# Twelve gather buffers instead of ten, with the norms' scales and offsets spread over the partitions by TensorE

## The chip, the cores and the metric

One core of a Trainium2 chip runs the whole program. The metric is the device time of one execution in microseconds (us). Of the engines, TensorE (PE) multiplies matrices into PSUM, VectorE (DVE) and ScalarE (ACT) do elementwise work, GpSimd (POOL) issues the gathers, and SyncE (SP) issues the other loads.

## The reference

One layer of a decoder on a stream x of 1024 tokens with 1024 channels, all in float32:

```
h = x @ w_in                     # split into the inputs of attention, retention and two gates
merged = sigmoid(gate_a) * (attn @ w_attn_branch) + sigmoid(gate_b) * (ret @ w_ret_branch)
x = layer_norm(ALPHA * x + merged @ w_out, ln_mix_gain, ln_mix_bias)
# PEER: 8 heads choose 16 of 128 x 128 single-neuron experts each, 128 experts per token
act = gelu(einsum("phkd,pd->phk", expert_down[experts], x))
y   = einsum("phk,phkd->pd", gates * act, expert_up[experts])
x = layer_norm(ALPHA * x + y, ln_ffn_gain, ln_ffn_bias)
```

Attention is a sliding window of 128 with eight heads, retention is chunkwise with four heads. Both norms run over the 1024 channels of a token, so their gain and bias are rows of 1024 numbers that are the same for every token. Tokens lie on partitions in the kernel.

## The kernel before

The 1024 tokens go in four blocks of 256, a block in two tiles of 128 tokens. Each token needs 128 experts, and down and up row of an expert are gathered together as one row of 8 KB. A tile has 128 slots; slot by slot an indirect DMA of POOL (L380) brings the row of every token, 1 MB a gather. Two slots make a group, so a block has 128 groups (64 a tile) and 256 gathers, and the whole run 1024.

The gathers land in `rows`, a ring of RING = 10 buffers, used in pairs. PLACE (L48) lays the 128 groups of a block out in rounds of five pairs; as 128 is no multiple of five, two of the 26 rounds have only four. Before POOL reuses a pair it waits until the up matmuls of the group that had it are done (`used_before`, L301, and the semaphore up_done).

A group g passes four engines. VectorE multiplies the down halves with x1 and sums (`dots`, L1126), ScalarE applies gelu and gate and makes two small diagonal matrices (`weigh`, L486 to L496), TensorE adds the up halves to `acc`, four PSUM banks, two per tile (`up`, L715), which frees the buffers.

Beside the groups of block b the engines work on two other things, each engine in an order written out by hand. The *mixer* of block b+1 is the list PARTS: projections (kv, qa, qr, kr, vr, gr, gate, query: L569 and L574), attention, retention, branches (L666), out (L679), norm (L941, L946), x1turn (transposes of x1, L689) and the search for the first tile's experts. `spread` (L322) hands the parts out over the groups by their effort, TensorE up to three parts ahead. The *tail* ranks the experts of the second tile of block b itself, at groups TAIL_AT. The first block's mixer runs ahead of all gathers up to the first experts (LEAD), the rest beside groups 0 to 30. Parts use the other four PSUM banks in turn, as USES counts them; a bank's next user waits until the last one's reader has emptied it.

When a tile's 64 groups are done, `finish` (L1081) on VectorE adds x1, takes mean and variance (L1097), the inverse root in small steps, and applies gain and bias in two operations (L1105, L1108); ScalarE then stores the tile (`store`). For tile 0 these steps stand at groups 70, 72 and 74, for tile 1 at groups 2, 3 and 4 of the next block. `publish` (L1074) copies the next block's x1 of tile 1 to its place once the old one is stored, at group 9, and ScalarE waits for it at part qa 0, as qr and kr overwrite its source. `lay` (L1071) copies x1 into the layout that the dot products read, at the last two groups of a tile.

Gain and bias of both norms lie in `par`, 4 x 1024 numbers repeated on each of the 128 partitions (16 KB of each partition's memory), loaded once by SP (L353).

## Time and profile before

| | |
|---|---|
| time, median of 3 runs | 3237.66 us (3235.24 to 3239.59) |
| the profiled execution | 3235.05 us |
| its span, first to last instruction | 3232.6 us |
| TensorE matmul busy | 2318.0 us, 72% |
| VectorE busy | 2187.4 us, 68% |
| GpSimd busy | 1165.0 us, 36% |
| ScalarE busy | 814.1 us, 25% |
| bytes moved by DMA | 1238.80 MB, 1073.81 MB of them gathers |
| chain that ended last | DMA 36%, PE 26%, DVE 21%, issue 12% |

The page gives busy time by engine, the span in 40 equal slices (about 81 us each; digits are tenths of busy time), the DMA queues, the chain of work that ended last, and the costliest groups of instructions with the idle time just before them and what ended it ("idle us <- releaser us"). L715 is line 715 of the kernel. Windows give the same busy times for stretches of the span, with the clock that TensorE was granted (PEclk, 1.00 is full), the DMA's busy share and its GB/s. An fp32 matmul of the program shows as two records.

### The profile page before, as it was taken

To read this page: it belongs to the slowest core of one execution; us is meant where nothing else is said; L and a number is where in the kernel's file an instruction comes from. 1 tells how busy PE (TensorE), PEld (TensorE's weight loads), DVE (VectorE), ACT (ScalarE), POOL (GpSimd) and SP (SyncE) were. 2 spreads that over 40 slices of the span, in tenths; PEclk is the share of its full clock that TensorE was granted. 3 is DMA by queue.
4 is the path that set the end of the run, shared out by engine and by line. 5 is a ranking of instruction groups with operands and counts; after the bars stand their busy time and mean duration, and the time that the engine had idled before them with its cause. 6 is when DMAs were issued, how large, how long until landed. Compare 5 with 4: busy or idle time off the path is not lost.

```text
span 3232.6 us, 35776 instructions
## 1 busy us (share of the span) xinstructions
PE 2318.0 (72%) x10624; PEld 1250.0 (39%) x10624; DVE 2187.4 (68%) x5292; ACT 814.1 (25%) x2961; POOL 1165.0 (36%) x1028
## 2 busy tenths in 40 slices
PE   8895657889886668787886568788778554555554
PEld 7794324465553324454443135454534100001000
DVE  1317788885478888865568778866577888765444
ACT  1101223422222233322222224322222222222222
POOL 0002433333332444433333434433333444445543
PEclk9998878999987888899888789899989777777777
DMA  4245999899999999999999999999999999999997
GB/s 184 89 159 215 416 416 390 354 390 422 421 407 402 403 415 410 402 421 421 421 414 417 395 405 420 393 415 421 421 421 415 380 419 421 422 406 421 421 422 325
DMA packets 170553, 1238.80 MB, mean 383 GB/s; under 512 B 18928, under 2 KB 19056, under 8 KB 20208
## 3 DMA queue, kind: packets, MB, share of 16 engines
q0 software_dynamic: 147456, 1073.81, 80.7%
q1 hardware_dynamic: 21744, 158.44, 12.3%
q10 hardware_dynamic: 1152, 4.19, 0.3%
q8 instruction: 87, 1.43, 0.2%
q14 instruction: 114, 0.93, 0.1%
HBM read 1232.17 MB, written 4.19 MB: 382 GB/s over the span
## 4 chain that ended last, share of the span: by engine, by line
DMA 36%; PE 26%; DVE 21%; issue 12%; ACT 3%; POOL 2%; DVEq 0%; POOLq 0%; ACTq 0%; SPq 0%
DMA rows<-rows_dram,expert 35%; PE ps L715 9%; PE ps L574 9%; DVE rows L1126 7%; POOL rows L380 2%; PE ps L569 2%; PE ps L679 2%; DVE rest L767 1%; DVE laid L1071 1%; PE ps L666 1%; ACT diag L496 1%; DMA weights<-weights_dram 1%; DVE onehot L975 1%; DVE onehot L980 1%; DVE part_e L982 1%
## 5 line engine op out<-in xcount | busy, mean ns | idle before, releaser
L380 POOL DMA_INDIRECT rows<-rows_dram,expert x1024 | 1164.8, 1138 | 2034.4 <-PE ps L715 1455.0
L1126 DVE CUSTOM_DVE_ANT_0 rows<-rows,laid 128x1024 f32<-128x1024 f32 x1024 | 1224.8, 1223 | 675.9 <-DMA rows<-rows_dram,expert 641.2
L715 PE MATMUL ps<-rows,diag 128*32 128x512 f32 x4096 | 1117.5, 745 | 752.1 <-ACT diag L496 751.9
L715 PEld LDWEIGHTS ps<-rows,diag 128*32 128x32 f32 x4096 | 211.2, 125 | 1518.6 <-ACT diag L496 1059.0
L574 PE MATMUL ps<-xT,weights 128*128 128x256 f32 x2880 | 662.1, 389 | 39.1 <-DVE ret L886 24.3
L574 PEld LDWEIGHTS ps<-xT,weights 128*128 128x128 f32 x2880 | 554.0, 195 | 194.2 <-issue 86.1
L486 ACT ACTIVATE hact<-hdot 128x2 f32<-128x2 f32 x512 | 103.9, 203 | 1960.7 <-DVE hdot L1126 1960.0
L496 ACT ACTIVATE diag<-const,hact 128x32 f32<-128x32 f32 x1024 | 272.8, 313 | 66.4 <-PE ps L715 50.3
L489 ACT ACTIVATE hact<-hact,gate 128x1 f32<-128x1 f32 x1024 | 245.6, 286 | 16.8
L569 PEld LDWEIGHTS ps<-weights,xT 128*128 128x128 f32 x1152 | 135.8, 198 | 18.7 <-issue 18.5
L569 PE MATMUL ps<-weights,xT 128*128 128x128 f32 x1152 | 138.5, 283 | 4.0 <-DVE merged L853 4.0
L679 PE MATMUL ps<-weights,merged 128*128 128x128 f32 x1024 | 123.3, 284 | 13.8 <-DVE merged L910 13.8
L679 PEld LDWEIGHTS ps<-weights,merged 128*128 128x128 f32 x1024 | 120.9, 199 | 25.7 <-issue 13.2
L1071 DVE COPY laid<-x 32x1024 f32<-32x1024 f32 x128 | 87.7, 685 | 2.3
L1126 DVE DVE_READ_ACCUMULATOR2_ANT hdot<- 128x1 f32 x1024 | 83.5, 82 | 0.0
L587 PE MATMUL ps<-kT,merged 64*128 64x256 f32 x128 | 42.6, 478 | 42.5 <-issue 16.6
L907 DVE SCALAR_TENSOR_TENSOR pick8k<-pick8k,ps 128x512 f32<-128x512 f32 x32 | 21.9, 683 | 63.5 <-PE ps L666 63.5
L666 PE MATMUL ps<-attnT,weights 128*128 128x256 f32 x256 | 63.0, 389 | 1.3 <-ACT pick8k L451 1.3
L666 PE MATMUL ps<-pick8k,weights 128*128 128x256 f32 x256 | 60.5, 379 | 0.0
L441 ACT ACTIVATE pick8k<-ps 128x512 f32<-128x512 f32 x40 | 23.5, 588 | 138.0 <-PE ps L574 97.4
L666 PEld LDWEIGHTS ps<-attnT,weights 128*128 128x128 f32 x256 | 46.6, 190 | 27.0 <-issue 21.6
L700 PE MATMUL ps<-keys,attnT 128*128 128x128 f32 x256 | 41.0, 309 | 20.6 <-ACT attnT L394 19.8
(148 smaller groups left out, 1413.1 us busy)
## 6 DMA issues: line engine op xcount, KB each, us to landing
weights<-weights_dram SPq DMA_DIRECT2D x140, 1024.0 KB, 9.1
rows<-rows_dram,expert POOLq DMA_INDIRECT x1024, 15.5
xT<-xT_dram SPq DMA_DIRECT2D x4, 1024.0 KB, 8.1
x1n<-xn_dram SPq DMA_DIRECT2D x4, 1024.0 KB, 13.4
out_dram<-x ACTq DMA_DIRECT2D x8, 512.0 KB, 8.0
par<-par_dram SPq DMA_DIRECT2D x1, 2308.0 KB, 15.1
const<-const_dram SPq DMA_DIRECT2D x1, 730.0 KB, 8.2
keys<-keys_dram SPq DMA_DIRECT2D x1, 128.0 KB, 14.9
```

Source lines behind the costliest of these rows:

```text
L380: pool.indirect_dma_start(out=rows[:, buf].rearrange("p a d -> p (a d)"), out_offset=None, in_=rows_d, in_offset=bass.IndirectOffsetOnAxis ...
L486: act.activation(hact[:, g % DEPTH, :], hdot[:, g % DEPTH, :], ACT.Gelu).then_inc(gelu_done, 1)
L489: ins = act.activation(hact[:, g % DEPTH, i:i + 1], hact[:, g % DEPTH, i:i + 1], ACT.Copy, scale=gate[:, t, s0 + i:s0 + i + 1])
L496: ins = act.activation(diag[:, g % 2, i, :], fold, ACT.Copy, scale=hact[:, g % DEPTH, i:i + 1])
L569: last = pe.matmul(o, xT[:, k, t * P:t * P + P], w[:, u, k, :], start=k == 0, stop=k == KD - 1)
L574: last = pe.matmul(bank[:, u * NT:u * NT + NT], w[:, u, k, :], xT[:, k, :], start=k == 0, stop=k == KD - 1)
L587: last = pe.matmul(bank[:, j * NT:(j + 1) * NT], qT[half, 2 * i + j, c * P:c * P + P], kT[half, c:c + 2, :].rearrange("p a n -> p (a n)"), ...
L666: last = pe.matmul(bank[:, side * NT:side * NT + NT], w[:, m % 2, side * 4 + k, :], src[:, k, :], start=k == 0, stop=k == 3)
L679: last = pe.matmul(o, merged[:, k, t * P:t * P + P], w[:, u, k, :], start=k == 0, stop=k == KD - 1)
L715: last = pe.matmul(acc[quadrant((s0 + i) % NQ), t, n * 512:n * 512 + 512], diag[:, g % 2, i, :], rows[:, buffer(g, i), 1, n * 512:n * 512 ...
L1071: ins = dve.tensor_copy(laid[quadrant(s), c, :], x1[quadrant(c), t, :])
L1126: ins = dve.tensor_tensor_reduce(rows[:, buf, 0, :], rows[:, buf, 0, :], laid[:, first + i, :], 1.0, 0.0, ALU.mult, ALU.add, hdot[:, g % D ...
```

## The change

RING becomes 12. The room comes from `par`, which loses its four norm rows. These lie now once, as 32 rows of 128 numbers, in `norms` on the first 32 partitions (the others are zeroed). A new helper, `over_all`, multiplies such a row over all partitions: the stationary operand is column `row` of the identity, repeated 128 times, the moving one is `norms`, so every partition of the output holds row `row`.

A new part `gains` in front of norm 0 fills the four mixer banks with gain and bias of the first norm (16 products); the norm operations read them from PSUM, and the banks are released after tile 1's norm. For the last norm `scale` (8 products) writes the gain over the tile's `acc` once VectorE has read it, and `shift` writes the bias over it once VectorE has applied the gain; the last operation of `finish` becomes `finish_end`. TensorE has scale at groups 72 and 3, shift at groups 76 and 5; VectorE has finish_end at groups 78 and 6. The tile's first up matmuls of the next block wait for out_ready instead of acc_read. The stores go from groups 77 and 4 to 80 and 8, publish from group 9 to 13, and ScalarE's wait for it from qa 0 to qr 0.

```diff
-RING = 10
+RING = 12
-    + [("out", n) for n in range(4)] + [("norm", 0), ("norm", 1), ("x1turn", 0), ("x1turn", 1)]
+    + [("out", n) for n in range(4)] + [("gains",), ("norm", 0), ("norm", 1), ("x1turn", 0), ("x1turn", 1)]
...
-    _n = {"scores": 2, "turn": 2, "ret_scores": 2, "ret_out": 2, "x1turn": 2, "norm": 0, "rank": 0, "pick": 0, "softmax": 0, "gates": 0, "probs": 0, "exp": 0, "deal": 0}
+    _n = {"gains": 4, "scores": 2, "turn": 2, "ret_scores": 2, "ret_out": 2, "x1turn": 2, "norm": 0, "rank": 0, "pick": 0, "softmax": 0, "gates": 0, "probs": 0, "exp": 0, "deal": 0}
...
-                        sp.dma_start(par[:, :], par_d).then_inc(par_landed, 16)
+                        sp.dma_start(par[:, :], par_d[:, 4 * D:]).then_inc(par_landed, 16)
+                        sp.dma_start(norms[quadrant(0), :], par_d[0:1, 0:4 * D].rearrange("o (k n) -> (o k) n", n=P)).then_inc(norms_landed, 16)
...
-                        if i == 0 and started(b):
-                            act.wait_ge(published, at(b, 1, 0))
...
+                        if part == ("qr", 0) and started(b):
+                            act.wait_ge(published, at(b, 1, 0))
...
-                if started(b):
-                    store(b - 1, 1)
...
+                    if g == HEAD + 3 and started(b):
+                        store(b - 1, 1)
...
-                    if g == TGROUPS + 13:
+                    if g == TGROUPS + 16:
                         store(b, 0)
...
+                    elif kind == "gains":
+                        if isinstance(b, int) and b == 0:
+                            pe.wait_ge(norms_landed, 16)
+                            pe.wait_ge(state_zeroed, 1)
+                        for i in range(4):
+                            pe.wait_ge(emptied[bank_no(*part, i)], free(b, *part, i))
+                            bank = bank_of(*part, i)
+                            for k in range(4):
+                                last = over_all(bank[:, k * P:k * P + P], MIX_NORM + 4 * bank_no(*part, i) + k)
+                            last.then_inc(bank_full, 1)
...
+            def over_all(out, row):
+
+                return pe.matmul(out, ident[:, row:row + 1].to_broadcast([P, P]), norms[:, :], start=True, stop=True, skip_group_check=True)
+
+            def scale(b, t):
+
+                pe.wait_ge(acc_read, at(b, TILES, t + 1))
+                for k in range(KD):
+                    last = over_all(acc[:, t, k * P:k * P + P], FINAL_NORM + k)
+                last.then_inc(final_spread, 1)
+
+            def shift(b, t):
+
+                pe.wait_ge(final_scaled, at(b, TILES, t + 1))
+                for k in range(KD):
+                    last = over_all(acc[:, t, k * P:k * P + P], FINAL_NORM + KD + k)
+                last.then_inc(final_spread, 1)
...
-                    pe.wait_ge(acc_read, at(b, TILES, t - 1))
+                    pe.wait_ge(out_ready, at(b, TILES, t - 1))
...
+                    if g == 3 and started(b):
+                        scale(b - 1, 1)
                     up(b, g)
...
+                    if g == HEAD and started(b):
+                        shift(b - 1, 1)
+                    elif g == TGROUPS + 8:
+                        scale(b, 0)
+                    elif g == TGROUPS + 12:
+                        shift(b, 0)
                     up(b, g - 1)
...
             up(BLOCKS - 1, GROUPS - 1)
+            scale(BLOCKS - 1, 1)
+            shift(BLOCKS - 1, 1)
...
+                        gain, bias = (ps[:, n:n + 2, :].rearrange("p a b -> p (a b)") for n in (0, 2))
+                        dve.wait_ge(bank_full, filled(b, "gains", 3))
                         dve.scalar_tensor_tensor(out=x1n[:, t, :], in0=x1n[:, t, :], scalar=mv[:, t, 0:1],
-                                                 in1=par[:, R_MG:R_MB], op0=ALU.subtract, op1=ALU.mult).then_inc(step, 1)
+                                                 in1=gain, op0=ALU.subtract, op1=ALU.mult).then_inc(step, 1)
...
-                                                 in1=par[:, R_MB:R_FG], op0=ALU.mult, op1=ALU.add).then_inc(x1_ready, 1)
+                                                 in1=bias, op0=ALU.mult, op1=ALU.add).then_inc(x1_ready, 1)
+                        if t == TILES - 1:
+                            dve.wait_ge(x1_ready, at(b, TILES, TILES))
+                            for i in range(4):
+                                dve.sem_inc(emptied[bank_no("gains", i)], 1)
...
-                dve.scalar_tensor_tensor(out=out, in0=out, scalar=fmv[:, 0:1], in1=par[:, R_FG:R_FB],
-                                         op0=ALU.subtract, op1=ALU.mult).then_inc(fin_step, 1)
-                dve.wait_ge(fin_step, count())
-                dve.scalar_tensor_tensor(out=out, in0=out, scalar=frstd[:, 0:1], in1=par[:, R_FB:R_GN],
-                                         op0=ALU.mult, op1=ALU.add).then_inc(out_ready, 1)
+                dve.wait_ge(final_spread, at(b, 2 * TILES, 2 * t + 1))
+                dve.scalar_tensor_tensor(out=out, in0=out, scalar=fmv[:, 0:1], in1=acc[:, t, :],
+                                         op0=ALU.subtract, op1=ALU.mult).then_inc(final_scaled, 1)
...
+            def finish_end(b, t):
+                out = x1[:, t, :]
+                dve.wait_ge(final_spread, at(b, 2 * TILES, 2 * t + 2))
+                dve.wait_ge(final_scaled, at(b, TILES, t + 1))
+                dve.scalar_tensor_tensor(out=out, in0=out, scalar=frstd[:, 0:1], in1=acc[:, t, :],
+                                         op0=ALU.mult, op1=ALU.add).then_inc(out_ready, 1)
...
-                    if g == MIX_START and not own:
+                    if g == HEAD + 1 and started(b):
+                        finish_end(b - 1, 1)
+                    elif g == TGROUPS + 14:
+                        finish_end(b, 0)
+                    if g == HEAD + 8 and not own:
                         publish(b)
```

## Rows read from the trace of the kernel before

**Rows 1.** The page: the span in 40 slices, and the gathers' DMA queue.

```profile
DMA  4245999899999999999999999999999999999997
GB/s 184 89 159 215 416 416 390 354 390 422 421 407 402 403 415 410 402 421 421 421 414 417 395 405 420 393 415 421 421 421 415 380 419 421 422 406 421 421 422 325
...
q0 software_dynamic: 147456, 1073.81, 80.7%
```

**Rows 2.** The page's costliest groups: count | busy, mean ns | idle before, releaser.

```profile
L380 POOL DMA_INDIRECT rows<-rows_dram,expert x1024 | 1164.8, 1138 | 2034.4 <-PE ps L715 1455.0
L1126 DVE CUSTOM_DVE_ANT_0 rows<-rows,laid 128x1024 f32<-128x1024 f32 x1024 | 1224.8, 1223 | 675.9 <-DMA rows<-rows_dram,expert 641.2
```

**Rows 3.** Windows: from:to, length, busy us of five engines, PEclk, DMA share, GB/s.

```profile
430.00:655.00 225.00, 158.28 (x732) 85.13 (x726) 196.46 (x586) 74.49 (x239) 75.22 (x70) 0.84 0.95 384
655.00:705.00 50.00, 42.95 (x279) 31.80 (x276) 42.59 (x89) 13.46 (x48) 17.36 (x14) 0.92 0.93 370
705.00:890.00 185.00, 164.50 (x868) 110.07 (x867) 96.83 (x200) 38.65 (x150) 65.47 (x60) 0.95 1.01 421
890.00:970.00 80.00, 69.93 (x328) 44.28 (x329) 57.94 (x141) 21.68 (x78) 30.26 (x27) 0.90 0.98 406
970.00:1065.00 95.00, 54.81 (x234) 26.98 (x236) 84.42 (x247) 23.75 (x85) 27.54 (x28) 0.77 0.98 397
1065.00:1210.00 145.00, 97.63 (x418) 46.25 (x416) 117.36 (x276) 39.49 (x149) 61.08 (x54) 0.84 1.00 413
1210.00:1350.00 140.00, 113.51 (x628) 64.39 (x624) 115.15 (x302) 54.26 (x174) 59.34 (x50) 0.87 1.00 407
1350.00:1800.00 450.00, 347.19 (x1608) 199.39 (x1608) 302.05 (x707) 107.03 (x408) 168.75 (x152) 0.88 1.01 418
1800.00:1880.00 80.00, 50.92 (x210) 25.21 (x208) 57.56 (x116) 16.58 (x69) 33.13 (x26) 0.83 0.97 391
1880.00:2030.00 150.00, 112.45 (x534) 59.67 (x532) 123.76 (x329) 52.09 (x178) 63.29 (x54) 0.87 1.00 414
2030.00:2130.00 100.00, 75.08 (x410) 42.17 (x411) 80.50 (x219) 34.53 (x114) 37.88 (x34) 0.85 0.99 392
2450.00:2560.00 110.00, 72.27 (x286) 31.51 (x288) 96.43 (x268) 29.73 (x110) 39.82 (x37) 0.81 0.96 389
2880.00:2920.00 40.00, 20.99 (x64) 3.96 (x64) 29.65 (x49) 9.73 (x40) 20.53 (x16) 0.74 0.96 387
```

**Rows 4.** VectorE's waits (total, times, longest) in 430:655, 705:890 and 970:1065.

```profile
DVE rows L1126 <- DMA rows<-rows_dram,expert: 3.8, 3, 1.4
DVE rows L1126 <- DMA rows<-rows_dram,expert: 85.4, 48, 3.6
DVE rows L1126 <- DMA rows<-rows_dram,expert: 1.1, 1, 1.1
```

**Rows 5.** Timeline of POOL from 900 us: start, length, instruction, idle before it.

```profile
903.28 1.89 POOL L380 DMA_INDIRECT rows<-rows_dram,expert  x1 [14.04 <-PE ps L715]
```

**Rows 6.** The chain that ended last, 214 to 256 us: start, length, what.

```profile
214.66 28.84 PE ps L679 x256
...
248.99 1.29 DVE x1n L941
...
254.17 1.98 PE ps L689 x8
```

**Rows 7.** The same chain at its end, 3221 to 3233 us.

```profile
3221.72 1.23 DVE x L1092
...
3226.97 1.30 DVE x L1105
...
3228.29 1.28 DVE x L1108
```

**Rows 8.** Timelines of TensorE and VectorE around 1117 us, groups 5 and 6.

```profile
1110.80 7.07 PE L574 MATMUL ps<-xT,weights 128*128 128x256 f32 x32
...
1118.55 1.22 DVE L1126 CUSTOM_DVE_ANT_0 rows<-rows,laid 128x1024 f32<-128x1024 f32 x1
```

More of the change, by code:

```diff
@@ L124 @@
 C_IDENT, C_DIST, C_RMASK, C_QDEC, C_KDEC, C_IOTA, C_FOLD, C_END = np.cumsum([0, P, 2 * P, RH * P, RH * P, RH, TOPK, Q]).tolist()
-R_MG, R_MB, R_FG, R_FB, R_GN, R_SINK, R_END = np.cumsum([0, D, D, D, D, RH * P, AH]).tolist()
+R_GN, R_SINK, R_END = np.cumsum([0, RH * P, AH]).tolist()
+MIX_NORM, FINAL_NORM = 0, 2 * KD
 def log_gammas():
@@ L171, in build @@
         par = sb("par", [P, R_END])
+        norms = sb("norms", [P, P])
         keys = sb("keys", [P, 2, NK])
@@ L237, in build @@
         const_landed, par_landed, keys_landed = sem("const_landed"), sem("par_landed"), sem("keys_landed")
+        norms_landed, final_spread, final_scaled = sem("norms_landed"), sem("final_spread"), sem("final_scaled")
         landed = [sem(f"weights_landed{b}") for b in range(WRING)]
@@ L1104, in finish @@
                 yield
-                dve.scalar_tensor_tensor(out=out, in0=out, scalar=fmv[:, 0:1], in1=par[:, R_FG:R_FB],
-                                         op0=ALU.subtract, op1=ALU.mult).then_inc(fin_step, 1)
-                dve.wait_ge(fin_step, count())
-                dve.scalar_tensor_tensor(out=out, in0=out, scalar=frstd[:, 0:1], in1=par[:, R_FB:R_GN],
-                                         op0=ALU.mult, op1=ALU.add).then_inc(out_ready, 1)
+                dve.wait_ge(final_spread, at(b, 2 * TILES, 2 * t + 1))
+                dve.scalar_tensor_tensor(out=out, in0=out, scalar=fmv[:, 0:1], in1=acc[:, t, :],
+                                         op0=ALU.subtract, op1=ALU.mult).then_inc(final_scaled, 1)
                 assert n == FIN_STEPS
                 yield
-            MIX_STEPS, TAIL_STEPS, FIN_STEPS, FIRST_STEPS = 192, 117, 15, 203
+            def finish_end(b, t):
[4 more added lines that the diff above has]
+                                         op0=ALU.mult, op1=ALU.add).then_inc(out_ready, 1)
+            MIX_STEPS, TAIL_STEPS, FIN_STEPS, FIRST_STEPS = 192, 117, 14, 203
             def dots(b, g):
@@ L1175, in _ @@
             dve.memset(v[:, 2, :], 0.0)
+            for n in range(1, NQ):
+                dve.memset(norms[quadrant(n), :], 0.0)
             dve.memset(state[:, :], 0.0).then_inc(state_zeroed, 1)
@@ L1189, in _ @@
                 pass
+            finish_end(BLOCKS - 1, 1)
 def kernel(**inputs):
```

## The prediction

> **What bounds the kernel now.** I read the page's 40 slices first. From the fifth slice on, nearly every one moves 416 to 422 GB/s and keeps the 16 DMA engines 90% busy or more, while the few others fall to between 354 and 407 [rows 1]. So the kernel is bound by gathering rows, with holes in it. One gather moves 1073.81 MB / 1024 = 1.049 MB [rows 1], which at 421 GB/s is 2.49 us. No slice of some length goes above 422, so a hole is the only thing that more gathers in flight can give back.
>
> Next I asked for the costliest groups. The issuer of the gathers sat idle 1455 us until TensorE's up matmuls (L715) had emptied a buffer; VectorE's dot products (L1126) sat idle 641 us until rows landed [rows 2]. In a steady stretch both waits are healthy: the ring is full of gathers in flight. They have to be told apart by stretch.
>
> So I cut the span where the GB/s changes, and took as shortfall of a stretch its length times (421 - GB/s)/421 [rows 3]. From 705 to 890 us there is none, though TensorE is busy 164.5 of 185 us. The other rows give, in order: 19.8 (430 to 655), 6.1, 2.9 (890 to 970), 5.4, 2.8, 4.7, 3.2, 5.7, 2.5, 6.9, 8.4 and 3.2 us, 71.5 us in all. Stretches not shown add some 2 us and are left out.
>
> The last view says whose fault a hole is: in 430 to 655 us the dot products waited for rows only 3.8 us, in 970 to 1065 us 1.1 us, but 85.4 us in the steady stretch [rows 4]. In the holes the rows lie landed and the engines are late (mixer of the next block, ranking of the second tile, laying x1 out); the ten buffers are then all landed or in use, and the DMA starves.
>
> **The change, part by part.** *Two more buffers.* While the engines are late, a deeper ring doesn't make them faster. It only lets the DMA run two gathers further ahead, 2 x 2.49 = 5.0 us, once for each stretch in which the engines don't catch up; the lead becomes time when the DMA bounds again. So a stretch gives back its shortfall, but 5.0 us at most. Six stretches are above that (430, 655, 970, 1800, 2030, 2450): 6 x 5.0 = 29.9. The five others that count are 2.8 + 4.7 + 3.2 + 2.5 + 3.2 = 16.3.
>
> The stretch from 890 counts nothing, and this is where I chose to follow PLACE. 128 groups in rounds of six need 22 rounds, four of them short (groups 30 to 34, 59 to 63, 94 to 98, 123 to 127). After a short round a buffer is still reused five groups on: groups 64 to 68 and 0 to 4 (four before at 64 to 67 and 0 to 3, so they gain), but also 35 to 39 and 99 to 103, which had five already. The hole after 890 stands behind the issue at 903.28 us, which waited 14.04 us [rows 5]. Two issues make a group and this is the 201st, so it is group 100, and its distance stays five. (A hole at group 35 lies in the capped stretch anyway.) Sum of the gain: 29.9 + 16.3 = 46.2 us, with 71.5 as the upper bound and zero as the lower.
>
> At this point a rule speaks against all of it. The trace shows 421 GB/s held for 185 us [rows 3]. The Trainium skill (DMA: Bandwidth & Descriptors, section Where 436 GB/s comes from) says that for transfers from HBM to SBUF the HBM side binds, at about 358 GB/s per core. By that rule stretches of 384 to 407 would be no holes and the ring worth nothing (a rival below); the trace disagrees.
>
> *Matmuls that spread the rows.* An fp32 128x128x128 product is two records. 256 such records ran in 28.84 us when TensorE had nothing but them, 0.113 us each; eight took 1.98 us, 0.247 each, after an idle stretch [rows 6]. Each block gets 16 products for the first norm and 2 x 16 for the last, 96 records: 10.8 us by the one, 23.7 us by the other. Most of them fall into 705 to 890 and its like, where 20.5 us are free [rows 3]; DMA hides them, so nothing in the sum. If that cover is gone, up to 24 us a block are the price.
>
> *The start*, before the first gather, is a chain without cover. The 16 spreading products (32 records, 3.6 us) follow the last out product at 243.5 and run beside the variance and the root; VectorE's first norm operation starts only at 248.99 [rows 6], so they cost nothing (up to 7.9 - 5.5 = 2.4 us at the slower rate). But the banks of the spread gains come free only after the second tile's norm, so x1turn of tile 0, which ran beside that norm, moves behind it: 1.98 us on the path.
>
> *The end*: scale (16 records) runs beside the statistics and the root, between 3222.95 and 3226.97 us [rows 7], 4.0 us against at most 3.95: covered. Shift cannot start before the product with the gain and nothing lies beside it: 1.8 to 3.9 us. I take 3.9, since TensorE has idled before it. The two norm operations take an operand in PSUM instead of SBUF; the one that has it today takes 1.23 us against 1.30 and 1.28 [rows 7], so nothing, or 0.1 us of gain.
>
> *New waits.* VectorE's second norm step (finish_end) waits for shift, and TensorE is in order. At group 5 of a block the projections kv and qa 0 stand ahead of shift; they ended at 1117.87 us, shift would end 1.8 us later at 1119.7, and the dot products of group 6, before which nothing waits, ended at 1119.77 [rows 8]. Covered, barely. Shift itself waits for VectorE's first norm step, one group earlier in the order; the up matmuls of group 4 and the projections' successors queue behind it. Gains waits for the drain of out 3 with the up matmuls of group 83 behind it, a delay of a dot pair at most (2.5 us), and x1turn of tile 0 waits for the second norm with group 87 behind it; from 705 to 890 DMA has slack for that. Price zero, with a bound of 7 us per wait, one projection (7.07) [rows 8]. Unless TensorE's lag is that long, the store, now three groups later, and the copy of x1's second tile, four groups later on VectorE, land before anyone asks: five groups of 5.0 us lie between the store and that copy, as before, and the wait of ScalarE for the copy moves from qa 0 to qr 0, five groups on. SP's queue carries a smaller par and one DMA more, once, ahead of keys, whose use is hundreds of us off: nothing.
>
> **Sum**: 3235.05 (the profiled execution: span 3232.6 and 2.45 around it) - 46.2 + 2.0 + 3.9 = 3194.7 us. The median of the runs is 2.6 us above the profiled one: 3197 us.
>
> **Rivals.** (1) *Everything returns*: the stretches I call one are several, with catching up in between; for it speaks that 430 to 655 has several separate holes, against it its 3.8 us of waiting. 3237.7 - 71.5 + 5.9 = 3172. (2) *Part is eaten*: some of the new waits fall into the stretches where the engines are late. Three or four uncovered projections of 7 us take 21 to 28 us: 3218 to 3225. (3) *The holes are not the ring's*: the DMA is slower there by itself (mixed loads, or the page's limit), nothing comes back and the fixed 5.9 us remain: 3244, within 0.2%. Against it: 421 also where weights stream (705 to 890) [rows 3]. By the rule quoted above it would be this one; it has a hundredth of the chance. (4) *Slower*: VectorE is held at the new waits by TensorE's in-order queue, one projection each time. Beside the start and the end, counted above, there are ten places (seven shifts, three gains), each worth 7.1 us if uncovered; gain less fixed costs is 40.3 us, so it turns slower by 0.2% from seven of them on, and ten give 3197 + 71 = 3268. For it speaks the cover of 0.1 us at group 6 [rows 8], against it that of the ten only the three at groups 3 to 6 lie where the engines are late (as from 1800 to 1880) [rows 3].
>
> **How the numbers follow.** Forecast (3185 to 3210) 0.64; everything returns (down to 3166) 0.10; part eaten (3210 to 3231) 0.12; not the ring's 0.08; slower 0.06. A measurement of this kernel tells about 0.2%, 6.5 us, from no change. Faster: 0.64 + 0.10 + 0.12 = 0.86; within: 0.08; slower: 0.06. The range runs from full return, 3172, to the forecast with 25 us eaten, 3222; it leaves out the last two cases and the ends of two others, under 2 in 10.
>
> **What would show it.** In the profile after: 430 to 655 still without waits of VectorE for rows, its GB/s up by 5.0/225, some 8 to 9; stretches like 1065 to 1350 at 421; the hole at group 100 still there; the first gather 2 us later; the last two norm operations 3 to 4 us apart instead of none. I am wrong if holes grow at groups 5 to 8 or 76 to 90 (new waits), if VectorE's waits for the spread rows add up to more than a few us, or if the holes of 430 to 655 close altogether.

## The result and the profile after

Twelve buffers are 0.27% faster: 3228.13 us median of 14 runs against 3236.03 of 14 runs of the kernel before, ratio 0.9973 (0.9966 to 0.998). That is 8 us, where 40 were forecast, and outside the range of 3172 to 3222. The profiled execution has a span of 3227.2 us, 5.4 less than before.

The page of the changed kernel, the lines that answer to [rows 1, 2], the new line of the spreading products (L723), and the gathers' time from issue to landing:

```profile
DMA  4245999999999999999999999999999999999996
GB/s 151 87 168 203 421 419 405 375 375 417 421 404 421 402 421 408 419 421 421 421 412 421 405 396 408 406 421 421 421 408 418 395 421 422 410 415 421 422 421 285
...
L385 POOL DMA_INDIRECT rows<-rows_dram,expert x1024 | 1157.9, 1131 | 2026.7 <-PE ps L748 1447.4
L1179 DVE CUSTOM_DVE_ANT_0 rows<-rows,laid 128x1024 f32<-128x1024 f32 x1024 | 1223.6, 1223 | 634.3 <-DMA rows<-rows_dram,expert 600.4
...
L723 PE MATMUL ps<-norms,const 128*128 128x128 f32 x384 | 53.0, 297 | 20.2 <-DVE x1n L962 10.9
...
rows<-rows_dram,expert POOLq DMA_INDIRECT x1024, 19.7
```

The full slices still move 419 to 422 GB/s, and the slices with holes are still there, though some have moved. The issuer waits for TensorE's up matmuls 1447 us (before: 1455), VectorE for rows 600 (641). The spreading products are busy 53.0 us in the whole run.

The windows of [rows 3] again, of the changed kernel (the same columns; TensorE, its weight loads, VectorE, ScalarE, GpSimd):

```profile
430.00:655.00 225.00, 160.49 (x732) 85.41 (x732) 195.77 (x584) 75.77 (x244) 74.60 (x72) 0.82 0.98 397
655.00:705.00 50.00, 42.51 (x259) 29.08 (x258) 41.94 (x89) 12.38 (x45) 15.04 (x14) 0.86 0.89 346
705.00:890.00 185.00, 170.57 (x957) 119.61 (x955) 99.66 (x204) 39.77 (x155) 64.37 (x58) 0.98 1.01 420
970.00:1065.00 95.00, 56.48 (x244) 28.58 (x244) 85.01 (x249) 24.31 (x88) 29.45 (x28) 0.79 1.00 415
1065.00:1210.00 145.00, 104.94 (x469) 53.07 (x466) 119.86 (x282) 41.12 (x155) 67.99 (x58) 0.86 1.00 414
1210.00:1350.00 140.00, 107.38 (x602) 60.40 (x601) 115.18 (x316) 53.27 (x170) 56.41 (x48) 0.88 1.00 413
1800.00:1880.00 80.00, 55.67 (x260) 29.09 (x256) 61.17 (x139) 16.31 (x67) 31.31 (x27) 0.84 0.95 380
2030.00:2130.00 100.00, 76.37 (x449) 46.32 (x446) 83.41 (x228) 35.52 (x119) 44.94 (x40) 0.87 0.99 409
```

430 to 655 gained 13 GB/s, but the next 50 us lost 24 (346 against 370), 1800 to 1880 lost 11, and 1065 to 1350 stands at 414 and 413, not at 421. Where the time went is read best from the dot products themselves: the 62nd, 318th, 574th and 830th are the second ones of group 30 of blocks 0 to 3, the 2nd and the last begin and end the row. Before:

```profile
300.50 1.23 DVE L1126 CUSTOM_DVE_ANT_0 rows<-rows,laid 128x1024 f32<-128x1024 f32 x1 [1.12 <-DMA rows<-rows_dram,expert]
...
469.23 1.22 DVE L1126 CUSTOM_DVE_ANT_0 rows<-rows,laid 128x1024 f32<-128x1024 f32 x1
...
1258.43 1.22 DVE L1126 CUSTOM_DVE_ANT_0 rows<-rows,laid 128x1024 f32<-128x1024 f32 x1
...
2008.88 1.22 DVE L1126 CUSTOM_DVE_ANT_0 rows<-rows,laid 128x1024 f32<-128x1024 f32 x1
...
2730.34 1.22 DVE L1126 CUSTOM_DVE_ANT_0 rows<-rows,laid 128x1024 f32<-128x1024 f32 x1
...
3216.22 1.23 DVE L1126 CUSTOM_DVE_ANT_0 rows<-rows,laid 128x1024 f32<-128x1024 f32 x1 [1.12 <-DMA rows<-rows_dram,expert]
```

The changed kernel:

```profile
303.05 1.26 DVE L1179 CUSTOM_DVE_ANT_0 rows<-rows,laid 128x1024 f32<-128x1024 f32 x1 [2.35 <-DMA rows<-rows_dram,expert]
...
471.63 1.22 DVE L1179 CUSTOM_DVE_ANT_0 rows<-rows,laid 128x1024 f32<-128x1024 f32 x1
...
1253.88 1.22 DVE L1179 CUSTOM_DVE_ANT_0 rows<-rows,laid 128x1024 f32<-128x1024 f32 x1
...
2003.84 1.22 DVE L1179 CUSTOM_DVE_ANT_0 rows<-rows,laid 128x1024 f32<-128x1024 f32 x1
...
2719.99 1.22 DVE L1179 CUSTOM_DVE_ANT_0 rows<-rows,laid 128x1024 f32<-128x1024 f32 x1
...
3206.50 1.22 DVE L1179 CUSTOM_DVE_ANT_0 rows<-rows,laid 128x1024 f32<-128x1024 f32 x1 [1.12 <-DMA rows<-rows_dram,expert]
```

The differences between neighbours are the five stretches of the table further down. From the first to the last dot product it takes 2903.5 us instead of 2915.7, so the gathers' part won 12.3 us, 7.1 of them before group 30 of block 1. The start took 2.6 back (the second dot product begins at 303.05 instead of 300.50; the first gather is 1.4 us later, 293.69 against 292.26), and the end 4.3: from the last dot product to the end of the span it takes 20.7 us instead of 16.4. 12.3 - 2.6 - 4.3 = 5.4. The start's part will turn out to be scatter, not the change's. The end, from the chain that ended last (start, length, what):

```profile
3217.94 1.29 DVE x L1155
3219.23 0.04 issue
3219.27 3.52 PE ps L723 x16
3222.80 0.02 issue
3222.82 1.28 DVE x L1164
```

The shift stands uncovered between the two norm operations, as foretold.

### The profile page after: what moved, and what is told of

Same layout as the page of the kernel before. It is cut to its first block, busy times and chain, and to the rows that moved or that the text cites. A ratio compares the mean times of both kernels' runs of the same rounds, so it can differ in the third digit from the quotient of the medians.

```text
span 3227.2 us, 36587 instructions
## 1 busy us (share of the span) xinstructions
PE 2345.2 (73%) x11008; PEld 1293.8 (40%) x11008; DVE 2185.3 (68%) x5295; ACT 813.8 (25%) x2961; POOL 1158.1 (36%) x1028
## 4 chain that ended last, share of the span: by engine, by line
DMA 33%; PE 29%; DVE 21%; issue 10%; ACT 3%; POOL 2%; DVEq 0%; POOLq 0%; ACTq 0%; SPq 0%
DMA rows<-rows_dram,expert 33%; PE ps L579 11%; PE ps L748 9%; DVE rows L1179 7%; PE ps L684 3%; PE ps L574 3%; POOL rows L385 2%; PE ps L671 2%; DVE laid L1120 1%; DVE rest L810 1%; DVE onehot L1024 1%; DVE onehot L1029 1%; DVE part_e L1031 1%; ACT diag L501 1%; DVE expert L1112 1%
## 5 line engine op out<-in xcount | busy, mean ns | idle before, releaser
L748 PE MATMUL ps<-rows,diag 128*32 128x512 f32 x4096 | 1097.3, 737 | 701.5 <-ACT diag L501 701.2
L579 PE MATMUL ps<-xT,weights 128*128 128x256 f32 x2880 | 664.2, 390 | 36.8 <-DVE ret L929 23.1
L574 PE MATMUL ps<-weights,xT 128*128 128x128 f32 x1152 | 134.7, 278 | 0.0
L723 PE MATMUL ps<-norms,const 128*128 128x128 f32 x384 | 53.0, 297 | 20.2 <-DVE x1n L962 10.9
L723 PEld LDWEIGHTS ps<-norms,const 128*128 128x128 f32 x384 | 49.7, 207 | 31.9 <-DVE x1n L962 11.3
L671 PE MATMUL ps<-pick8k,weights 128*128 128x256 f32 x256 | 60.5, 379 | 0.0
## 6 DMA issues: line engine op xcount, KB each, us to landing
rows<-rows_dram,expert POOLq DMA_INDIRECT x1024, 19.7
```

What stands on the lines that cost most here:

```text
L574: last = pe.matmul(o, xT[:, k, t * P:t * P + P], w[:, u, k, :], start=k == 0, stop=k == KD - 1)
L579: last = pe.matmul(bank[:, u * NT:u * NT + NT], w[:, u, k, :], xT[:, k, :], start=k == 0, stop=k == KD - 1)
L671: last = pe.matmul(bank[:, side * NT:side * NT + NT], w[:, m % 2, side * 4 + k, :], src[:, k, :], start=k == 0, stop=k == 3)
L723: return pe.matmul(out, ident[:, row:row + 1].to_broadcast([P, P]), norms[:, :], start=True, stop=True, skip_group_check=True)
L748: last = pe.matmul(acc[quadrant((s0 + i) % NQ), t, n * 512:n * 512 + 512], diag[:, g % 2, i, :], rows[:, buffer(g, i), 1, n * 512:n * 512 ...
```

## Experiments

Theory A: the lead of two gathers is cashed only where VectorE's waits for rows alone hold the groups back, once or twice, not in each stretch. Theory B: the ring gives its 46 us and the new products and waits eat 30 of them. The table has all runs; the stretches are worked out from the same six dot products as above (start to group 30 of block 0, then to group 30 of blocks 1, 2, 3, then to the last).

| kernel | median us | ratio to before (95%) | to 0.30 | to 1.30 | to 2.30 | to 3.30 | to last |
|---|---|---|---|---|---|---|---|
| before | 3236.03 | | 168.7 | 789.2 | 750.5 | 721.5 | 485.9 |
| changed | 3228.13 | 0.9973 (0.9966 to 0.998) | 168.6 | 782.3 | 750.0 | 716.1 | 486.5 |
| ring_only | 3217.71 | 0.9946 (0.9932 to 0.9959) | 168.0 | 776.9 | 748.5 | 717.3 | 486.0 |
| spread_only | 3245.16 | 1.0030 (1.0018 to 1.0042) | 168.6 | 790.9 | 752.9 | 720.0 | 487.1 |
| rounds_steady | 3227.16 | 0.9970 (0.9959 to 0.998) | 168.9 | 780.3 | 750.1 | 718.7 | 486.0 |
| ring8 | 3334.35 | 1.0299 (1.0284 to 1.0315) | 180.1 | 819.9 | 775.7 | 748.1 | 491.6 |
| gains_free | 3225.21 | 0.9959 (0.9945 to 0.9973) | 168.0 | 782.0 | 751.0 | 717.7 | 486.2 |
| early_rows | 3222.13 | 0.9953 (0.9939 to 0.9967) | 169.5 | 780.3 | 749.8 | 717.6 | 486.2 |
| lag_mid | 3248.99 | 1.0031 (1.0019 to 1.0044) | 169.4 | 800.2 | 751.2 | 718.3 | 485.9 |
| lag_steady | 3231.78 | 0.9983 (0.9973 to 0.9993) | 169.0 | 783.0 | 751.0 | 718.1 | 486.2 |
| lag_late | 3258.22 | 1.0069 (1.0050 to 1.0087) | 168.2 | 794.1 | 753.4 | 729.2 | 486.3 |
| twice_mid | 3266.22 | 1.0067 (1.0044 to 1.009) | 168.6 | 797.7 | 761.1 | 727.9 | 486.5 |
| twice_late | 3238.54 | 0.9992 (0.9980 to 1.0003) | 169.2 | 787.6 | 750.8 | 718.1 | 486.1 |
| up_first | 3283.98 | 1.0143 (1.0126 to 1.0159) | 188.7 | 792.0 | 761.1 | 731.6 | 486.3 |
| ring_only_up_first | 3278.22 | 1.0128 (1.0112 to 1.0144) | 189.8 | 789.5 | 761.0 | 730.4 | 486.1 |
| before_up_first | 3309.01 | 1.0225 (1.0210 to 1.0239) | 190.0 | 798.4 | 774.7 | 742.0 | 486.1 |
| deep_edges | 3226.34 | 0.9968 (0.9956 to 0.998) | 167.6 | 782.4 | 749.8 | 719.6 | 486.1 |
| deep_mid | 3221.35 | 0.9953 (0.9938 to 0.9968) | 169.5 | 777.2 | 748.9 | 719.6 | 486.0 |
| up_mid | 3218.85 | 0.9947 (0.9934 to 0.9961) | 169.0 | 777.3 | 750.0 | 717.2 | 486.2 |

Each ratio is to runs of the kernel before on the same chip; its medians there lay between 3236.2 and 3240.9 us, so small differences between rows of different groups of runs are read from the ratios. The stretches come from one profiled execution each. gains_free and early_rows are the same program up to group 95 of the last block, and their stretches differ by up to 1.7 us: a difference of that size in one stretch tells nothing.

**The two halves of the change.** ring_only is the kernel before with

```diff
-RING = 10
+RING = 12
...
+        flat = sb("flat", [P, 2])
...
-                                                 in1=par[:, R_MG:R_MB], op0=ALU.subtract, op1=ALU.mult).then_inc(step, 1)
+                                                 in1=flat[:, 0:1].to_broadcast([P, D]), op0=ALU.subtract, op1=ALU.mult).then_inc(step, 1)
```

> The kernel before with RING = 12 and nothing else: the norms read a column of ones and a column of zeros in place of gain and bias (so gains and biases are left out), which makes the room; no product that spreads, no new wait, no moved store. Theory A (the lead of two gathers is cashed once or twice, not in each stretch): about 11 us under the kernel before, 3225 (3218 to 3230). Theory B (the ring gives the 46 us of the forecast and the new products and waits take some 30 of them back): 3190 (3185 to 3200).

spread_only is the changed kernel with RING = 10.

> The changed kernel with RING = 10: the products, the new waits and the moved steps without the deeper ring. Theory A: the fixed costs that the two traces show, 1.4 us at the start and 4.3 at the end, 3242 (3238 to 3246). Theory B: these and 30 us of new waits, 3272 (3262 to 3280).

The ring alone gives 19.5 us (3217.71 against 3237.24 in the same runs), the rest alone costs 7.9 (17.5 and 9.7 by the ratios); together 11.6 less, and the whole change showed 8. So the halves add up to within 4 us, and theory B falls: the new products and waits ate 8 to 10 us, not 30. The ring itself gives less than half of the 46. It isn't quite theory A's 11 either. Its five stretches against those of before: 0.8, 12.3, 2.0, 4.2 and -0.1 us; the one from group 30 of block 0 to group 30 of block 1 gives two thirds, and the two behind it 6. Its records:

```profile
301.40 1.23 DVE L1127 CUSTOM_DVE_ANT_0 rows<-rows,laid 128x1024 f32<-128x1024 f32 x1 [2.21 <-DMA rows<-rows_dram,expert]
...
1246.27 1.22 DVE L1127 CUSTOM_DVE_ANT_0 rows<-rows,laid 128x1024 f32<-128x1024 f32 x1
...
1994.73 1.22 DVE L1127 CUSTOM_DVE_ANT_0 rows<-rows,laid 128x1024 f32<-128x1024 f32 x1
...
3198.00 1.23 DVE L1127 CUSTOM_DVE_ANT_0 rows<-rows,laid 128x1024 f32<-128x1024 f32 x1 [1.12 <-DMA rows<-rows_dram,expert]
```

Within the second stretch 8.5 us come between groups 60 and 72 of block 0. The second dot products of these two groups, before and in ring_only, 76.5 and 68.0 us apart:

```profile
655.97 1.23 DVE L1126 CUSTOM_DVE_ANT_0 rows<-rows,laid 128x1024 f32<-128x1024 f32 x1 [0.60 <-DMA rows<-rows_dram,expert]
...
732.43 1.24 DVE L1126 CUSTOM_DVE_ANT_0 rows<-rows,laid 128x1024 f32<-128x1024 f32 x1 [1.15 <-DMA rows<-rows_dram,expert]
...
655.83 1.22 DVE L1127 CUSTOM_DVE_ANT_0 rows<-rows,laid 128x1024 f32<-128x1024 f32 x1
...
723.79 1.22 DVE L1127 CUSTOM_DVE_ANT_0 rows<-rows,laid 128x1024 f32<-128x1024 f32 x1
```

Here stands the kernel before's short round: at groups 64 to 67, and at 0 to 3 of the later blocks, it reuses a buffer four groups on, ring_only five. So a part of the gain can be that of this distance and not that of two more gathers in flight; ten buffers with the short rounds elsewhere were not run.

**The depth below, and where the short rounds stand.** ring8 is the kernel before with RING = 8.

> The kernel before with RING = 8. Theory A (a lead is worth less the deeper the ring already is): the step from 8 to 10 costs several times the 11 us of the step from 10 to 12, 3265 to 3290. Theory B (each stretch gives 5 us per pair of buffers): 46 to 60 us, 3282 to 3296, the same as the step from 10 to 12 gives without the new products.

8 to 10 is worth 97 us, 10 to 12 19.5: five times less for the same step (with eight, a buffer is reused four groups on everywhere, without short rounds). Both theories were too low for the first. rounds_steady keeps RING = 12 and moves the short rounds:

```diff
-PLACE = [j for r in range(_ROUNDS) for j in range(RING // PAIR - ((r + 1) * _SHORT // _ROUNDS > r * _SHORT // _ROUNDS))]
+PLACE = [j for r in range(_ROUNDS) for j in range(RING // PAIR - (12 <= r < 12 + _SHORT))]
```

> The changed kernel with the four rounds of five pairs put together at groups 72 to 91, where VectorE waits for rows in every block, so that a buffer is reused five groups on at groups 77 to 96 and six groups on everywhere else. Theory A with the short rounds as what takes the lead away: the holes right behind groups 35, 64, 99 and 0 add up to 27 us by the windows of the changed kernel; 10 to 20 us come back, 3208 to 3218. If the short rounds only happen to stand there: within 3 us of 3228. Theory B says nothing of them: within 3 us of 3228.

Nothing: 3227.16. The page shows why. Slices of 81 us, GB/s:

```profile
GB/s 150 88 168 204 421 421 409 367 379 404 419 421 420 406 421 421 411 422 421 400 422 421 420 384 418 397 418 421 410 411 421 396 421 422 421 422 416 422 421 282
```

The slice with the hole at group 100 (the 12th) is full now, 421 instead of 404, but the 10th and the 20th have new holes, 404 and 400 instead of 417 and 421. In windows of 5 us from 290 us on, all that lie under 408 GB/s add up, by length x (421 - GB/s)/421, to 76.7 us before, 62.2 in the changed kernel and 60.5 here. Moving the short rounds closed the hole at group 100 and opened others of about the same sum.

**A part one group early.** The new part gains counts an effort of one in the hand-out, and so shifts others: gr 0 of the first block's mixer comes at group 61 instead of 62. VectorE's waits from 640 to 740 us in the changed kernel:

```profile
DVE merged L891 <- ACT pick8k L446: 6.8, 1, 6.8
DVE pick8k L950 <- PE ps L671: 4.8, 2, 2.8
```

gains_free gives the part no effort:

```diff
+    ("branch", "ret_out", "norm"), 3) | {("gains",): 0} | ...
```

> The changed kernel with the effort of the part gains set to zero, so that every part of the mixer is handed out at the group at which the kernel before had it (with an effort of one, gr 0 of the first block comes at group 61 instead of 62 on VectorE, and seven others move by one group too). Theory C (the new part's place in the hand-out, not its products, cost 6 us in block 0, where VectorE waited 6.8 us for ScalarE at group 61): 3222 (3219 to 3225), and the step at group 61 falls from 10.6 to under 4 us. Rival (the new products and waits themselves cost what the changed kernel lacks against the ring alone): 3226 to 3230.

That wait is gone; in the same window VectorE waits for rows instead:

```profile
DVE rows L1179 <- DMA rows<-rows_dram,expert: 11.2, 9, 3.3
```

From group 60 to 72 of block 0 it takes 69.5 us instead of 75.3, the 5.8 us that were expected. But at group 30 of block 1 only 0.2 of them are left (782.0 against 782.3), or 2.0 in early_rows below, the same program up to there; the median fell by 2.9, and the intervals of the ratios overlap. Theory C is right on the spot and not in the sum: most of the time won in the middle of a block was lost again by group 30 of the next.

early_rows adds to gains_free that TensorE spreads the last tile's rows at group 96 of the last block into the mixer's four banks, idle by then, and that the last two norm operations read them there.

```diff
+                    elif g == TGROUPS + 32 and not mix:
+                        last_rows(b)
...
-            scale(BLOCKS - 1, 1)
-            shift(BLOCKS - 1, 1)
```

> As gains_free, and the last tile's gain and bias are spread at group 96 of the last block into the four banks that the mixer no longer needs, so that nothing is spread behind the last up matmuls. If the 4.3 us that the trace shows at the end are the uncovered shift: 4 us under gains_free, 3218 (3214 to 3221). If they are something else: the same as gains_free.

3.1 us less in the medians, whose intervals overlap; the trace shows the step itself. The end of its VectorE timeline has the two operations 1.4 us apart, without a product between them:

```profile
3217.70 1.28 DVE L1168 SCALAR_TENSOR_TENSOR x<-x,fmv,ps 128x1024 f32<-128x1024 f32 x1
3219.10 1.28 DVE L1177 SCALAR_TENSOR_TENSOR x<-x,frstd,ps 128x1024 f32<-128x1024 f32 x1
```

**Which engine sets the pace, and where.** Three kernels add work to VectorE behind the dot products of 24 groups, in lag_mid:

```diff
+                    if 32 <= g < 56:
+                        for n in range(4):
...
+                            dve.memset(lag[:, :], 0.0).then_inc(lagged, 1)
```

> The changed kernel with four small memsets of VectorE, some 0.7 to 1 us, behind the dot products of groups 32 to 55 of each block: 17 to 24 us a block. Theory A (these groups are paced by the engines in blocks 0 to 2, whatever the depth of the ring): 12 to 24 us in block 0, half of it or more in blocks 1 and 2, nothing in block 3, which has no mixer: 35 to 65 us more, 3263 to 3293. Theory D (the holes there come from buffers alone, the engines have time to spare): at most 10 us more, under 3238.

> The same memsets behind the dot products of groups 72 to 95, where VectorE waits for rows in every block. Theory A: DMA hides them, 0 to 8 us more, 3228 to 3236. If VectorE bounds everywhere and the waits for rows are only jitter: 50 us or more.

> The changed kernel with the four memsets (0.94 us a group, 22.6 us a block) behind the dot products of groups 100 to 123. Theory F (the engines set the pace at the end of blocks 0 to 2): 12 to 22 us in each of them, nothing in block 3, 36 to 68 us more, 3264 to 3296. If the ends of the blocks are no such place: 3 to 25 us more, 3231 to 3253.

What was added, in lag_mid (count | busy, mean ns | idle before): 90.4 us, 22.6 a block.

```profile
L1215 DVE MEMSET lag<- 128x128 f32 x384 | 63.4, 165 | 27.0
```

By the table's stretches against the changed kernel, lag_mid costs 18.0 us in block 0, 1.2 and 2.2 in blocks 1 and 2 and nothing in block 3; lag_steady 0.7, 1.0 and 2.0; lag_late 11.9, 3.4 and 13.1. So VectorE sets the pace in the middle of block 0, as theory A had it, and at the ends of blocks 0 and 2, which is theory F for two ends of three; hardly in the middle of blocks 1 and 2, where theory A had expected half of what was added. The table's cut at group 30 hides that lost time can come back. By the dot products lag_late falls 13.8 us behind between groups 96 and 124 of block 1 too, and has 9.4 of them back at group 10 of block 2; lag_mid falls 6.2 behind from group 30 to 50 of block 1 and has 5.1 back at group 72.

Two kernels load TensorE instead: twice_mid runs the products of vr and gr twice, twice_late those of queries 2 to 5.

```diff
+                                    for _ in range(1 if isinstance(b, int) and b == 0 or kind == "kv" else 2):
```

> The changed kernel with the four projections vr and gr computed twice over for blocks 1 to 3 (the second pass overwrites the first with the same numbers): 4 times 7 to 8 us of TensorE, some 30 us, at groups 52 to 63 of block 0 and 30 to 44 of blocks 1 and 2. Theory G (in blocks 1 and 2 it is TensorE's lateness with the up matmuls, not VectorE and not the depth, that leaves the holes): 15 to 30 us in each of blocks 0, 1 and 2, 45 to 90 us in all, 3273 to 3318. If TensorE has time to spare in the middle of blocks 1 and 2 as VectorE had: 15 to 30 us from block 0 alone, 3243 to 3258.

> The changed kernel with four of the eight query projections (2 to 5) computed twice over for blocks 1 to 3: 4 times 7 us of TensorE, 28 us, at groups 103 to 110 of block 0 and 98 to 107 of blocks 1 and 2. Theory F (the engines set the pace at the end of a block): 12 to 28 us in each of the three, 3264 to 3312. If only VectorE does: under 12 us in each, 3228 to 3260.

The line of vr and gr in twice_mid has 85.8 us more than its 134.7 in the changed kernel, 28.6 a block:

```profile
L575 PE MATMUL ps<-weights,xT 128*128 128x128 f32 x1920 | 220.5, 277 | 0.0
```

It costs 15.4, 11.1 and 11.8 us in the three blocks with a mixer, 39 to 54% of what was added, where VectorE's work cost 5 and 10% in blocks 1 and 2 (1.2 and 2.2 of 22.6). So in the middle of blocks 1 and 2 the gathers feel TensorE's projections and hardly VectorE's work; theory G gets a part of it. The two loads differ in density as well, 28.6 us within 12 to 15 groups against 22.6 spread over 24, and how much of the difference is the engine and how much the density was not tested. At the ends 26.8 us a block (744.7 against 664.2 us on the line that the queries share with other projections) cost 5.3, 0.8 and 2.0: there TensorE counts little, though this load is as dense.

**The order of TensorE.** up_first sets the up matmuls ahead of the mixer's parts in each group.

```diff
+                    up(b, g - 1)
                     if own and g <= FOLLOW_END:
...
-                    up(b, g - 1)
```

> The changed kernel with TensorE's order turned in each group: the up matmuls of group g - 1 first, then the mixer parts handed out at g (before, the parts stand ahead of the up matmuls). Theory E (the rings' depth is eaten by the time from the dot products to the end of the up matmuls, 12.0 us in the mean in the changed kernel, 20 to 29 us in groups 60 to 100 of block 0, because projections stand ahead of them): the mean falls by 3 us or more, most of the remaining 62 us of holes close, 3190 to 3212. Theory A (the engines' own pace, whatever the order): the parts come later by what the up matmuls came earlier, 3222 to 3240.

> The ring alone (ones and zeros for gain and bias) with the same turned order. Theory E: 10 to 25 us under ring_only's 3217.7, 3193 to 3208. Theory A: 3212 to 3230.

> The kernel before, ten buffers, with the same turned order. Theory E: a buffer is free some 3 us earlier, which is worth about as much as one buffer more (2.5 us a gather), so 10 to 20 us under the kernel before, 3216 to 3227. Theory A: 3230 to 3245.

All three are slower, by 56 us than the changed kernel, 61 than ring_only and 72 than the kernel before, and theory E falls twice over: the time from the start of a group's first dot product to the end of its up matmuls hardly moved (before_up_first 8.5 us against 8.8 before, up_first 8.6 against 9.3 in the changed kernel, where the expectation says 12.0; means over the 512 groups of the trace), and the parts came later, which is presumably what cost the time. By the dot products up_first loses 20.1 us in groups 0 to 30 of block 0 and 8.4, 12.9 and 21.2 us in groups 100 to 127 of blocks 0 to 2; it wins 6.9, 6.4 and 7.1 us in their groups 50 to 100. In this order, with TensorE's parts later, the ring is worth 31 us (3309.01 to 3278.22).

**Where the depth counts, and whether a gain lasts.** Theory F: a lead lasts only to the next place where the engines set the pace. deep_edges and deep_mid are ring_only with

```diff
+PLACE = [j for n in [6] * 4 + [5] * 16 + [6] * 4 for j in range(n)]
...
+PLACE = [j for n in [5] * 8 + [6] * 8 + [5] * 8 for j in range(n)]
```

> The ring alone (ones and zeros for gain and bias) with twelve buffers, but used five pairs deep at groups 30 to 103 of each block and six deep only from 104 to 127 and 0 to 29. Theory F (a lead lasts only to the next place where the engines set the pace, and the blocks' ends are such places; there it counts): ring_only gained 5 us around the end of block 0 and some 6 around the ends of blocks 1 and 2, so 9 to 13 us under the kernel before, 3224 to 3228. If the depth counts in the middle of the blocks: under 5 us, 3232 to 3237.

> The same with six pairs only at groups 46 to 87 and five elsewhere. Theory F: what ring_only gained at groups 60 to 84 of block 0, 6 to 8 us, and nothing in blocks 1 and 2, since VectorE there made up 21 us of added work without loss: 3229 to 3231. The forecast's rule (each stretch gives back up to 5.0 us): the stretches of groups 46 to 87 in blocks 0, 1 and 2 give 5 + 4 + 5 us, 3222 to 3224.

10.2 us from the edges, 15.2 from the middle, 19.5 from both: by the medians 5.9 us of the two are the same time (8, give or take 8, by the ratios). That would fit theory F, what one place gives another no longer can. But both kernels also lack the reuse distance of four, as none of their rounds is short, and this they share: between groups 60 and 72 of block 0 deep_edges, only five deep there, gains 3.9 us (deep_mid 11.1). So the common time isn't shown to be a lead handed on. deep_mid has the size of the forecast's rule (14) and not its places: 12.0 us in block 0 (rule: 5), 1.6 and 1.9 in blocks 1 and 2 (rule: 9). Theory F had its places and half of the size, and the size of deep_edges.

up_mid is early_rows with up_first's order at groups 50 to 99 alone (MID, LATE = 50, 100).

> early_rows with TensorE's turned order (up matmuls first) at groups 50 to 99 only; up_first won 7 us in block 0 and 6 to 7 in blocks 1 and 2 there and lost 56 in all at groups 0 to 49 and 100 to 127. If these gains last: some 20 us under early_rows, 3200 to 3206. Theory F (the end of the block takes a lead away): 0 to 8 us under it, 3214 to 3223.

3.3 us under early_rows, again with intervals that overlap. In groups 50 to 100 it wins 1.6, 1.8 and 1.8 us, not 6 to 7, and in blocks 1 and 2 nothing of it is left at group 104: what up_first won there it had lost before. up_mid is the fastest kernel here that leaves nothing out, 0.53% under the kernel before (0.39 to 0.66), where the changed kernel is 0.27% under it.

## Why the prediction was right and wrong

**What bounds.** Held. 705 to 890 us moved 420 GB/s, ring8 lost 97 us, and the 12th slice rose from 404 to 421 GB/s when the short rounds moved. So the holes depend on when buffers come free, not on a DMA that is slower there by itself, and rival 3 (3244) is out. The Trainium skill (HBM Reference, section Specifications (TRN2)) puts a core that streams alone at about 425 GB/s and gives 358 as the share when both cores of a pair stream; the 421 of this one core agrees with the first.

**The gain of 46.2 us: this step failed.** It said that two more gathers are worth "5.0 us, once for each stretch in which the engines don't catch up", and counted eleven stretches. The ring alone gave 19.1 us between the first and the last dot product:

| until group 30 of block | counted | the ring alone |
|---|---|---|
| 1 (stretches 430, 655, 970, 1065) | 17.8 | 13.1 |
| 2 (1210, 1350, 1800, 1880) | 15.4 | 2.0 |
| 3 (2030, 2450) | 10.0 | 4.2 |
| to the end (2880) | 3.2 | -0.1 |

In block 0 the cap of 5.0 us for each stretch came near: 430 to 705 us was counted with 10 us and gave 8.7 (groups 30 to 72), though the distance of four fell away there too. What was wrong is to take the stretches of blocks 1 and 2 as independent incomes: they gave 6 us of 25. Their holes are mostly 1 to 5 us each and stand close together, and holes closed at one place came back at others: rounds_steady moved holes and kept their sum, and of the 5.8 us that gains_free won 0.2 to 2.0 were left at group 30 of the next block. That the same happened to the ring's lead in blocks 1 and 2 is argued from these two, not shown. The stretch to group 30 of block 2 takes 748.5 to 753.4 us in every kernel of the table with ten or twelve buffers that leaves TensorE's order and the projections in the middle alone. The Trainium skill (Perfetto Trace Analysis, section Optimization Strategy) says that consistent bubbles on the engine that should be saturated can mean too few buffers. From 8 to 10 it is so here (97 us), from 10 to 12 much less (19.5), so the bubbles alone didn't tell what more buffers are worth.

**Fixed costs.** The end was put at 3.9 us, and 3.52 stood between the norm operations (4.3 to the end of the span): right in kind and nearly in size. The start was put at 2.0 us and the first gather came 1.4 later, but that is luck. The chain at the start, changed, then before ([rows 6] has the rest):

```profile
216.22 28.84 PE ps L684 x256
...
255.51 3.66 PE ps L704 x16
...
260.05 7.14 PE ps L579 x32
...
293.69 1.07 POOL rows L385
...
257.03 8.75 PE ps L574 x32
...
292.26 1.07 POOL rows L380
```

The out products, ahead of the first spreading product, already began 1.56 us later (216.22 against 214.66). That is scatter: they begin at 214.5 to 216.6 us in the kernels with the spreading and at 214.6 to 216.2 in those without. From them to the first gather it takes 77.47 us against 77.60. x1turn did move behind the norm as foretold, 3.66 us instead of 1.98, but the projection behind it took 7.14 instead of 8.75. So the start's term measured nothing. The change without the ring cost 7.9 us where 5.9 were counted; the end has about half of it, the rest lies beside the gathers.

**New waits at price zero.** Held on the whole: VectorE waited for spread rows 7.1 us in all, 3.6 of them at the end. But one of the signs of being wrong did show: a hole grew while groups 6 to 9 of block 2 passed VectorE (1860 to 1880 us, 321 GB/s against 410 before, 4.75 us), where VectorE had waited 2.1 us for the spread bias at group 6; spread_only has it as well (345). Its stretch is no longer than before, 750.0 us. Nothing was said of the hand-out: the effort of the new part moved gr 0, with 6.8 us of waiting on the spot and 2.9 in the medians, within their scatter.

**The order of the rounds.** The hole at group 100 is still there, as foretold: its issue came at 901.39 us. That the distance explains it holds (rounds_steady closed it); closing it gained nothing, as others opened.

**Rivals.** Rival 2 (part is eaten, 3218 to 3225) came nearest in time, but by new waits at 7 us each, which didn't come. Rivals 1 (3172) and 4 (3268) are out. The range missed because every case inside it started from the 46.2 us.

**What stays open.** Why the stretch to group 30 of block 2 keeps its 748 to 753 us whether the ring is ten or twelve deep. Projections share in them (twice_mid), but no kernel with shorter or finer projections was tried. Which of block 0's 13 us belong to the lead and which to the reuse distance of four at groups 0 to 3 and 64 to 67 isn't told apart either; the 3.9 us of deep_edges at groups 60 to 72 point to some of it, and ten buffers without that distance would tell.

## What to carry to other kernels

A lead in a ring is a state, not an income: two more buffers gave 13 us around one block and 6 in the two behind it, and time won at one place was mostly lost again further on. So holes of one trace must not be added up as gains. Ask for each stretch which engine paces it by adding a known load there; 22.6 us of VectorE cost 18.0 us in one block and 1.2 in the next, at the same groups. A new step in a planned order moves others: the weight of one given to the new part cost 5.8 us on the spot.

## What the runs showed that was not expected

The step from 8 to 10 buffers is worth five times the step from 10 to 12 (97 and 19.5 us), with the same 421 GB/s at the top. The gathers' time from issue to landing grew from 15.5 to 19.7 us with the ring, 4.2 of the 5.0 us that two gathers take: most of the added depth waits in the DMA queue. The spreading products kept TensorE busy 138 ns a record (53.0 us for 384), where the row of 256 of [rows 6] took 113; the mean of 297 ns on their line is that of single records, which overlap. And the DMA's busy share tells little of a hole: 2030 to 2130 us before stood at 0.99 with 392 GB/s, 705 to 890 at 1.01 with 421 [rows 3], and in the changed kernel 1065 to 1350 reads 1.00 with 414 and 413.
